# The skip term of a Mamba-2 block seeded into PSUM by VectorE instead of by a diagonal matmul

## The chip, the cores and the metric

The kernel runs on the eight cores of one Trainium2 chip. Each core works alone on one prompt stream of 4096 tokens and four sample streams of 64 tokens; no core waits for another. The metric is the device time of the slowest core in microseconds (us). A core has TensorE for matmuls (PE in the profile, PEld for its weight loads), VectorE (DVE), ScalarE (ACT), GpSimd (POOL) and SyncE (SP), which issues most transfers.

## The reference

One layer of a hybrid encoder. A projection of the normed input gives the columns of a gated MLP branch and of a Mamba-2 branch; both branch outputs go through one output projection, a residual add and a last RMSNorm. The change touches the Mamba-2 branch:

```
y, h_last = ssd_scan(xs, dt, a, bm, cm, h0, chunk)
y = (y + xs * d_skip[:, None]).reshape(bsz, seqlen, D_B)
y = rms_norm(y * jax.nn.silu(z), norm_w)
```

`ssd_scan` is the sum over the tokens of a chunk (a masked, decayed product of C and B, times x) and the contribution of the carried state. `xs * d_skip` is the skip term: 1024 channels, 16 heads of 64 channels, one factor per head.

## The kernel before

The kernel has two phases. The first computes projections, convolution and the gated MLP's activations, and spills them to HBM. The second, which the change touches, walks over 34 tiles of 128 tokens (tiles 0 to 31 are the prompt, 32 and 33 the samples). It is written out by hand: each engine has its own program (`pe_scan`, `act_scan`, `dve_scan`, `pool_scan`, `sp_scan`) that runs in the order of its text, and semaphores join them.

Iteration `t` of the PE program does, in order: `cb(t+1)` (L1464, the product of C and B), `decay(t+1,0)` (L1475), `inner(t,0)`, `decay(t+1,1)`, `out_a(t-1,0)` (L1545, eight matmuls of 512 columns), `decay(t+1,2)` and `decay(t+1,3)`, two `z_block`s (L1454, sixteen matmuls; only for t from 4 to 31, half as wide from 28 on), `inner(t,1)`, `expo(t+1)` (L1487), `out_a(t-1,1)`, `gram(t-1)` (L1535), `state(t)` (L1527) and `out_b(t-1,0)`, `out_b(t-1,1)` (L1554). `inner(t,g)` makes one half (512 channels) of y for the tile: four matmuls with the diagonal matrix `diagD` (L1500, the skip term, which start the sum in bank 0 of `R2`), eight matmuls with the masked decay `Mt` (L1506, the sum over tokens, adding to the same bank), four with the state `hTb` (L1516, into bank 1 of `R2`).

Iteration `t` of the DVE program: `cb_mask(t+1)` (L1737), `y_half(t,0)`, `add_a(t-1,0)` (L1749), `m_half(t+1,0)` (L1743), `y_half(t,1)`, `m_half(t+1,1)`, `add_a(t-1,1)`, `diag(t-1)` (L1763 and L1764, which leave the sum of squares), `state_add(t)` (L1772, twice) and two `add_b(t-1)` (L1756). `y_half` is three instructions of 512 elements a partition: L1725 scales the state's part, L1728 adds it to bank 0 of `R2` in place, L1732 multiplies by silu(z) and writes `bT`; `b_ready` counts the last.

ACT, per iteration: four `lexp(t+1,g)` (L1636, exponentials of the decay matmuls), two `silu_z`, `eexp`, `rstd2(t-1)` (L1657 and L1658, which wait for `diag`), `state_copy(t+1)` (L1651, `hTb`), `final(t-2)` (L1663 to L1667). The decay matmuls use the two banks of `R1` in turn: `decay(t+1,1)` waits for `cb_mask` (`CBm_ready`), `decay(t+1,2)` and `decay(t+1,3)` for the first and the second `lexp` of the same tile (`L_ready`). POOL scales the state (L1829), the x of the state update (L1822) and the output (L1853).

## Time and profile before

| | |
|---|---|
| median of 3 runs | 1275.02 us (1272.77 to 1275.61) |
| the profiled execution's own time | 1276.32 us |
| its span (first to last instruction of the slowest core, core 5) | 1275.2 us |
| spans of the eight cores | 1263.3 to 1275.2 us |
| mean granted TensorE clock, each core | 0.965 to 0.969 |
| PE busy / DVE busy / ACT busy / POOL busy | 1142.2 / 874.4 / 730.8 / 440.9 us |

The rows below are of core 5. Time stands in us from the start of its span. The second phase begins at about 696 us. A busy figure is not a bound: it says how long an engine had an instruction, not who waited for it. In the timeline an instruction that follows another on its engine without a wait starts a little before the other ends, since they are pipelined.

### The profile page before, as it was taken

To read this page: it belongs to the slowest core of one execution; us is meant where nothing else is said; L and a number is where in the kernel's file an instruction comes from. 1 tells how busy PE (TensorE), PEld (TensorE's weight loads), DVE (VectorE), ACT (ScalarE), POOL (GpSimd) and SP (SyncE) were. 2 spreads that over 40 slices of the span, in tenths; PEclk is the share of its full clock that TensorE was granted. 3 is DMA by queue.
4 is the path that set the end of the run, shared out by engine and by line. 5 is a ranking of instruction groups with operands and counts; after the bars stand their busy time and mean duration, and the time that the engine had idled before them with its cause. 6 is when DMAs were issued, how large, how long until landed. Compare 5 with 4: busy or idle time off the path is not lost.

```text
span 1275.2 us, 23786 instructions; the slowest of 8 cores (1263.3 to 1275.2 us)
## 1 busy us (share of the span) xinstructions
PE 1142.2 (90%) x7112; PEld 588.0 (46%) x7112; DVE 874.4 (69%) x1359; ACT 730.8 (57%) x1280; POOL 440.9 (35%) x338
## 2 busy tenths in 40 slices
PE   4857999699999999999969589999999999999865
PEld 3433444244444444444446244555555555555543
DVE  2554887678788787868875468666777677667643
ACT  5244657347373736454635436777777777777532
POOL 4211313214232323224452214444444444445242
PEclk9978999899999999999979789999999999999998
DMA  8999465744535361414472856565656575655332
GB/s 238 165 168 181 122 170 134 145 148 129 162 103 160 101 189 62 145 58 124 126 178 74 256 136 171 144 182 141 185 142 176 153 180 153 157 155 171 104 116 83
DMA packets 211739, 187.70 MB, mean 147 GB/s; under 512 B 83129, under 2 KB 185101, under 8 KB 209502
## 3 DMA queue, kind: packets, MB, share of 16 engines
q1 hardware_dynamic: 195918, 174.64, 48.2%
q0 software_dynamic: 15696, 11.54, 7.8%
q8 instruction: 61, 1.00, 0.3%
q14 instruction: 64, 0.52, 0.2%
HBM read 112.44 MB, written 69.36 MB: 143 GB/s over the span
## 4 chain that ended last, share of the span: by engine, by line
PE 64%; DVE 12%; issue 8%; ACT 6%; DMA 5%; SPq 4%; POOL 1%; DVEq 0%; ACTq 0%; POOLq 0%
PE R L656 15%; PE MO L1554 9%; PE MO L1545 9%; DVE acc L969 7%; PE R L1454 7%; PE R L627 4%; PE R L628 4%; PE R L1475 3%; DMA XF<-xp 2%; PE R L1506 2%; PE R L1516 2%; PE R L1487 1%; PE R L1563 1%; PE R L1527 1%; PE R L1535 1%
## 5 line engine op out<-in xcount | busy, mean ns | idle before, releaser
L969 DVE SCALAR_TENSOR_TENSOR acc<-raw,cst,acc 128x512 f32<-128x512 bf16 (+1 forms) x324 | 280.1, 870 | 73.0 <-ACT raw L796 34.0
L656 PE MATMUL R<-xT,Wx 128*128 128x512 bf16 (+1 forms) x864 | 192.7, 371 | 10.5 <-ACT raw L796 8.7
L1101 POOL TENSOR_TENSOR aTr<-mx,ug 128x512 bf16<-128x512 f32 (+1 forms) x72 | 87.1, 1209 | 325.0 <-DVE mx L1009 324.9
L1853 POOL TENSOR_TENSOR XR<-XR,nf_bc 128x1024 f32<-128x1024 f32 x34 | 80.0, 2354 | 287.2 <-ACT XR L1667 287.2
L656 PE MATMUL R<-xT,Wg 128*128 128x512 bf16 (+1 forms) x576 | 132.0, 373 | 17.4 <-DVE ug L1002 12.4
L656 PE MATMUL R<-xT,Wu 128*128 128x512 bf16 (+1 forms) x576 | 131.0, 371 | 8.3 <-DVE ug L1002 8.3
L1545 PE MATMUL MO<-Wo,aT 128*128 128x512 bf16 x544 | 129.9, 382 | 0.0
L1554 PE MATMUL MO<-Wo,bT 128*128 128x512 bf16 x544 | 124.8, 383 | 0.6 <-DVE XR L1749 0.6
L656 PEld LDWEIGHTS R<-xT,Wx 128*128 128x128 bf16 x864 | 80.8, 98 | 95.0 <-issue 17.8
L788 ACT ACTIVATE acc<-R,cst 128x512 f32<-128x512 f32 (+1 forms) x108 | 81.5, 755 | 72.5 <-PE R L656 69.1
L769 ACT COPY VS<-R 128x1024 f32<-128x1024 f32 x34 | 34.3, 1014 | 147.0 <-PE R L628 147.0
L1725 DVE TENSOR_TENSOR ye<-R,Et 128x512 f32<-128x512 f32 x68 | 47.0, 691 | 101.2 <-PE R L1516 101.2
L627 PE MATMUL R<-Wv,xT 128*128 128x512 bf16 x272 | 104.3, 383 | 9.0 <-DMA xT<-hd 8.7
L628 PE MATMUL R<-Wv,xT 128*128 128x512 bf16 x272 | 104.6, 385 | 0.0
L1454 PE MATMUL R<-xT,Wv 128*128 128x512 bf16 (+1 forms) x480 | 101.6, 365 | 0.0
L656 PEld LDWEIGHTS R<-xT,Wg 128*128 128x128 bf16 x576 | 55.9, 100 | 79.8 <-issue 23.1
L1636 ACT ACTIVATE Mt<-R 128x512 bf16<-128x512 f32 x136 | 73.6, 590 | 28.3 <-PE R L1475 27.7
L656 PEld LDWEIGHTS R<-xT,Wu 128*128 128x128 bf16 x576 | 56.6, 99 | 71.7 <-issue 11.3
L1829 POOL TENSOR_TENSOR hTf<-hTf,cdp 128x1024 f32<-128x1024 f32 x32 | 73.0, 2280 | 28.0 <-ACT hTb L1651 27.6
L1554 PEld LDWEIGHTS MO<-Wo,bT 128*128 128x128 bf16 x544 | 53.2, 98 | 61.1 <-issue 3.8
L1743 DVE TENSOR_TENSOR Mt<-Mt,CBm 128x1024 bf16<-128x1024 bf16 x68 | 69.0, 1016 | 11.2 <-ACT Mt L1636 11.1
L1545 PEld LDWEIGHTS MO<-Wo,aT 128*128 128x128 bf16 x544 | 49.7, 98 | 56.3 <-issue 2.7
(247 smaller groups left out, 2003.3 us busy)
## 6 DMA issues: line engine op xcount, KB each, us to landing
XF<-xp SPq DMA_DIRECT2D x32, 512.0 KB, 5.1
XR<-xp SPq DMA_DIRECT2D x32, 512.0 KB, 4.1
yp<-XR SPq DMA_DIRECT2D x32, 512.0 KB, 2.7
actd<-actb SPq DMA_DIRECT2D x96, 128.0 KB, 1.9
aT<-atd SPq DMA_DIRECT2D x17, 512.0 KB, 4.6
xtd<-xT SPq DMA_DIRECT2D x8, 1024.0 KB, 6.8
atd<-aTr SPq DMA_DIRECT2D x64, 128.0 KB, 3.8
xT<-xtd SPq DMA_DIRECT2D x8, 1024.0 KB, 6.6
```

Of the source, the lines that this page charges most:

```text
L627: nc.tensor.matmul(P[:, 0:512], lhsT=lh, rhs=Wv[:, kk, 0:512], start=(kk == 0), stop=(kk == 7))
L628: ins = nc.tensor.matmul(P[:, 512:1024], lhsT=lh, rhs=Wv[:, kk, 512:1024], start=(kk == 0), stop=(kk == 7))
L656: ins = nc.tensor.matmul(P[:, 0:T], lhsT=W[:, kk, c * 128:(c + 1) * 128], rhs=X[:, kk, 0:T], start=(kk == 0), stop=(kk == 7))
L788: nc.scalar.activation(out=acc[:, p % 3, 0:T], in_=P, func=AF.Identity, scale=cwb[:, p, 3:4], bias=cwb[:, p, 4:5])
L969: ins = nc.vector.scalar_tensor_tensor(out=A, in0=src, scalar=cwb[:, p, k:k + 1], in1=A, op0=ALU.mult, op1=ALU.add)
L1101: aT_ready.inc(nc.gpsimd.tensor_tensor(out=aTr[h % 4][:, 0:T], in0=mx[:, h % 2, 0:T], in1=ug[h % 2][:, 0:T], op=ALU.mult))
L1454: ins = nc.tensor.matmul(B[b][:, 0:T], lhsT=Wz[:, k, zb * 128:(zb + 1) * 128], rhs=xT[xb][:, k, 0:T], start=(k == 0), stop=(k == 7))
L1545: ins = nc.tensor.matmul(O[c], lhsT=aT[f % 2][:, k, 128 * r:128 * r + 128], rhs=Wo[:, k, c * 512:(c + 1) * 512], start=(k == 0), stop=(k = ...
L1554: ins = nc.tensor.matmul(O[c], lhsT=bT[t % 2][:, k, :], rhs=Wo[:, 8 + k, c * 512:(c + 1) * 512], start=(k == 0), stop=(k == 7))
L1636: L_ready.inc(nc.scalar.activation(out=Mt[t % 2][:, 512 * g:512 * g + 512], in_=R1[:, b * 512:b * 512 + 512], func=AF.Exp))
L1829: hdec_ready.inc(nc.gpsimd.tensor_tensor(out=v3(hTf[hf_][:], 64), in0=v3(hTf[hf_][:], 64), in1=cd.unsqueeze(2).to_broadcast([128, 16, 64]) ...
L1853: fin_ready.inc(nc.gpsimd.tensor_tensor(out=XR[(t - 2) % 3][:], in0=XR[(t - 2) % 3][:], in1=nf_bc[:], op=ALU.mult))
```

## The change

The four diagonal matmuls of `inner` stay only for the very first half tile. For the 67 others, a new VectorE function `skipped(t,g)` writes x times its factor as float32 into bank 0 of `R2`, and the matmuls of the sum over tokens add to what stands there. `skipped(t,1)` follows `y_half(t,0)`, which empties the bank, and `skipped(t+1,0)` follows `y_half(t,1)`. PE waits for the new semaphore `dx_ready` where it waited for `b_ready`. `diagD` is built for four blocks, not eight.

```
-        diagD = sb("diagD", (128, 8, 128), BF16)
+        diagD = sb("diagD", (128, 4, 128), BF16)
...
-                pe.wait_ge(*read_Y[0])
-                pe.wait_ge(sel_set, 1)
-                for q in range(4):
-                    k = 4 * g + q
-                    nc.tensor.matmul(R2[:, q * 128:(q + 1) * 128], lhsT=diagD[:, k, :], rhs=xbc[f % 2][:, k, tk], start=(q == 0), stop=False,
-                                     skip_group_check=True)
+                if t == 0 and g == 0:
+                    pe.wait_ge(*read_Y[0])
+                    pe.wait_ge(sel_set, 1)
+                    for q in range(4):
+                        nc.tensor.matmul(R2[:, q * 128:(q + 1) * 128], lhsT=diagD[:, q, :], rhs=xbc[0][:, q, tk], start=(q == 0), stop=False,
+                                         skip_group_check=True)
+                else:
+                    pe.wait_ge(dx_ready, 2 * t + g)
                 pe.wait_ge(M_ready, 2 * t + g + 1)
...
-                read_Y[0] = (b_ready, 2 * t + g + 1)
...
+            def skipped(t, g):
+
+                f, r, k = t // 2, t % 2, 2 * t + g
+                dve.wait_ge(b_ready, k)
+                dve.wait_ge(ld_half[f % 2], 32 * (f // 2 + 1))
+                dx_ready.inc(nc.vector.tensor_tensor(out=v3(R2[:, 0:512], 128), in0=xbc[f % 2][:, 4 * g:4 * g + 4, 128 * r:128 * r + 128],
+                                                     in1=dsk_pp[:, 4 * g:4 * g + 4].unsqueeze(2).to_broadcast([128, 4, 128]), op=ALU.mult))
...
-            for j in range(8):
+            for j in range(4):
                 ins = nc.vector.tensor_scalar(out=diagD[:, j, :], in0=identF[:], scalar1=dsk_pp[:, j:j + 1], scalar2=None, op0=ALU.mult)
...
                 if t < 34:
                     y_half(t, 0)
+                    skipped(t, 1)
                 if t >= 1:
                     add_a(t - 1, 0)
                 if t + 1 < 34:
                     m_half(t + 1, 0)
                 if t < 34:
                     y_half(t, 1)
+                if t + 1 < 34:
+                    skipped(t + 1, 0)
                 if t + 1 < 34:
                     m_half(t + 1, 1)
```

On VectorE, second half of an iteration, before (`XF` and `VS` are the buffers that hold `xbc`, `cst` holds the factors, `R` is PSUM, `MO` the PSUM of the output projection):

```order
L1725 TENSOR_TENSOR ye<-R,Et 128x512 [waits s_yo_full,s_E_ready]
L1728 TENSOR_TENSOR R<-R,ye 128x512 [waits s_yoe_ready,s_yd_full]
L1732 TENSOR_TENSOR bT<-R,xh 128x512 [waits s_ydd_ready]
L1743 TENSOR_TENSOR Mt<-Mt,CBm 128x1024 [waits s_L_ready]
L1749 TENSOR_TENSOR XR<-MO,XR 128x512 [waits s_a_full]
L1763 TENSOR_TENSOR dgj<-R,identF 128x128 [waits s_gram_full,s_diag_ready]
L1764 TENSOR_REDUCE sB<-dgj 128x1 [waits s_dve_own]
```

The same place of the changed program, whose line numbers are 2 to 10 higher:

```order
L1727 TENSOR_TENSOR ye<-R,Et 128x512 [waits s_yo_full,s_E_ready]
L1730 TENSOR_TENSOR R<-R,ye 128x512 [waits s_yoe_ready,s_yd_full]
L1734 TENSOR_TENSOR bT<-R,xh 128x512 [waits s_ydd_ready]
L1742 TENSOR_TENSOR R<-VS,cst 128x512 [waits s_b_ready]
L1753 TENSOR_TENSOR Mt<-Mt,CBm 128x1024 [waits s_L_ready]
L1759 TENSOR_TENSOR XR<-MO,XR 128x512 [waits s_a_full]
L1773 TENSOR_TENSOR dgj<-R,identF 128x128 [waits s_gram_full,s_diag_ready]
L1774 TENSOR_REDUCE sB<-dgj 128x1 [waits s_dve_own]
```

The write stands between the multiplication into `bT`, for whose end it waits, and everything that leads to the sum of squares.

On PE, around `inner(t,1)`, before:

```order
L1454 MATMUL R<-xT,Wv 128x512 x7
L1500 MATMUL R<-XF,diagD 128x128 [waits s_b_ready]
L1500 MATMUL R<-XF,diagD 128x128 x3
L1506 MATMUL R<-Mt,XF 64x128 [waits s_M_ready]
L1506 MATMUL R<-Mt,XF 64x128 x7
```

And in the changed program:

```order
L1455 MATMUL R<-xT,Wv 128x512 x7
L1509 MATMUL R<-Mt,XF 64x128 [waits s_dx_ready,s_M_ready]
L1509 MATMUL R<-Mt,XF 64x128 x7
L1518 MATMUL R<-XF,hTb 128x128 [waits s_yoe_ready,s_hTb_ready]
L1518 MATMUL R<-XF,hTb 128x128 x3
```

The four diagonal matmuls are gone, and the first matmul of the sum over tokens now also waits for the write.

## Rows read from the trace of the kernel before

**Rows 1.** Stretch; busy PE, PEld, DVE, ACT, POOL (instructions); granted clock; DMA.

```profile
792.00:1141.30 349.30, 346.14 (x2394) 178.15 (x2393) 241.22 (x391) 258.31 (x438) 150.10 (x69) 1.00 0.59 160
```

**Rows 2.** Timeline, `cb` of iteration 5 and 28 (start, us, engine, line, idle before).

```profile
792.19 0.27 PE L1464 MATMUL R<-VS 128*128 128x128 bf16 x2
...
1141.32 0.28 PE L1464 MATMUL R<-XF 128*128 128x128 bf16 x2
```

**Rows 3.** Timeline, VectorE from `y_half(22,1)` on, and ACT's answer.

```profile
1058.93 0.69 DVE L1725 TENSOR_TENSOR ye<-R,Et 128x512 f32<-128x512 f32 x1 [2.97 <-PE R L1516]
1059.80 0.70 DVE L1728 TENSOR_TENSOR R<-R,ye 128x512 f32<-128x512 f32 x1 [0.17 <-DVE ye L1725]
1060.60 0.69 DVE L1732 TENSOR_TENSOR bT<-R,HN 128x512 bf16<-128x512 f32 x1
1061.21 0.68 DVE L1743 TENSOR_TENSOR Mt<-Mt,CBm 128x1024 bf16<-128x1024 bf16 x1
1061.81 0.68 DVE L1749 TENSOR_TENSOR XR<-MO,XR 128x512 f32<-128x512 f32 x1
1062.80 0.28 DVE L1764 TENSOR_REDUCE sB<-dgj 128x1 f32<-128x128 f32 x1
1063.17 0.30 ACT L1657 ACTIVATE sB<-sB,cst 128x1 f32<-128x1 f32 x1 [1.58 <-DVE sB L1764]
```

**Rows 4.** Timeline, `lexp` and the PE after it, to `y_half(23,1)`.

```profile
1066.91 0.38 PE L1475 MATMUL R<-XF 128*128 128x512 bf16 x1
...
1067.93 1.06 ACT L1636 ACTIVATE Mt<-R 128x512 bf16<-128x512 f32 x2
...
1068.86 0.65 PE L1475 MATMUL R<-XF 128*128 128x512 bf16 x2
...
1069.35 3.61 PE L1454 MATMUL R<-xT,Wv 128*128 128x512 bf16 x16
...
1072.80 0.39 PE L1500 MATMUL R<-VS,diagD 128*128 128x128 bf16 x4
1073.12 0.41 PE L1506 MATMUL R<-Mt,VS 128*64 128x128 bf16 x8
...
1074.04 0.69 DVE L1725 TENSOR_TENSOR ye<-R,Et 128x512 f32<-128x512 f32 x1 [2.98 <-PE R L1516]
```

**Rows 5.** Timeline, the first half of iteration 23.

```profile
1065.68 0.75 DVE L1756 SCALAR_TENSOR_TENSOR XR<-MO,sB,XR 128x512 f32<-128x512 f32 x1 [0.74 <-PE MO L1554]
1065.74 0.39 PE L1500 MATMUL R<-VS,diagD 128*128 128x128 bf16 x4
...
1066.35 0.41 DVE L1737 CAST CBm<-R 128x256 bf16<-128x256 f32 x1
```

**Rows 6.** Timeline, `m_half` beside GpSimd in iteration 23.

```profile
1069.85 1.22 DVE L1743 TENSOR_TENSOR Mt<-Mt,CBm 128x1024 bf16<-128x1024 bf16 x1
1070.48 2.35 POOL L1829 TENSOR_TENSOR hTf<-hTf,cdp 128x1024 f32<-128x1024 f32 x1
...
1072.79 1.90 POOL L1822 TENSOR_TENSOR xdd<-XF,wdec 128x1024 bf16<-128x1024 bf16 x1
```

**Rows 7.** One line's instructions (min/median/max ns), and the costliest group of the page (busy us, mean ns).

```profile
L1743 DVE TENSOR_TENSOR Mt<-Mt,CBm x68: 678/922/1985, 715.2 to 1215.9; 128x1024 bf16<-128x1024 bf16 x68
...
L969 DVE SCALAR_TENSOR_TENSOR acc<-raw,cst,acc 128x512 f32<-128x512 bf16 (+1 forms) x324 | 280.1, 870 | 73.0 <-ACT raw L796 34.0
```

**Rows 8.** Timeline, places outside the steady stretch: iterations 1, 2 and 33.

```profile
738.06 0.58 PE L1475 MATMUL R<-XF,VS 128*128 128x512 bf16 x1 [12.10 <-DMA XF<-rd]
...
755.04 0.69 DVE L1732 TENSOR_TENSOR bT<-R,xh 128x512 bf16<-128x512 f32 x1 [0.46 <-DVE R L1728]
755.88 0.38 PE L1500 MATMUL R<-VS,diagD 128*128 128x128 bf16 x4 [0.39 <-DVE bT L1732]
...
1243.15 0.38 PE L1500 MATMUL R<-XF,diagD 128*128 128x128 bf16 x4 [0.84 <-DVE bT L1732]
...
1248.68 0.37 PE L1527 MATMUL R<-xdd,XF 64*128 64x512 bf16 x1 [1.76 <-DVE hTf L1772]
```

More of the change, by code:

```diff
@@ L1393, in build_nc @@
         b_ready = sem("b_ready")
+        dx_ready = sem("dx_ready")
         gram_full = sem("gram_full")
```

## The prediction

> **What bounds the kernel now.** I read the busy time by stretch first, then the timeline of single iterations, then followed waits backwards. From iteration 5 to iteration 27 TensorE holds an instruction nearly all the time (346.14 of 349.30 us, at full granted clock), while VectorE is busy for 241.22 us and ScalarE for 258.31 [rows 1]. That looks like a TensorE bound, with 108 us of free VectorE to take work over. The 23 iterations take 1141.32 - 792.19 = 349.13 us, 15.18 each [rows 2], and the undisturbed ones 15.11.
>
> The timeline says something else: there is a closed ring through three engines that has no slack left. It starts where `y_half(22,1)` starts, at 1058.93, and is followed in this way:
> - VectorE runs L1725, L1728, L1732, `m_half`, `add_a` and `diag` one behind the other, and `diag` ends at 1062.80 + 0.28 = 1063.08 [rows 3]: 4.15 us.
> - ScalarE has idled 1.58 us for just this [rows 3]; it starts 0.09 later, at 1063.17, and works through `rstd2`, `state_copy`, `final` and the first two `lexp` with no idle mark in between; the second ends at 1067.93 + 1.06 = 1068.99 [rows 4]: 5.82 us.
> - TensorE's second decay matmul of the pair begins at 1068.86 + 0.65 - 0.38 = 1069.13 [rows 4], 0.14 behind that `lexp`. The next work begins 0.22 after it, at 1069.35. Without a wait the pair would also be 0.22 apart, and the second would begin at 1069.08: TensorE waits only 0.05 us, and a reader of busy shares sees nothing.
> - The two z blocks take 3.45 (1069.35 to 1072.80), the diagonal matmuls 0.32 (to 1073.12), the rest to the start of `y_half(23,1)` 0.92 (1074.04) [rows 4].
> The sum is 4.15 + 0.09 + 5.82 + 0.14 + 0.22 + 3.45 + 0.32 + 0.92 = 15.11 us, the period. So TensorE and the ring are level, within 0.05 us at this point: shortening TensorE alone gains only where it is in the ring, and lengthening VectorE inside it costs in full.
>
> A second place: `decay(t+1,1)` waits for `cb_mask`. That ends at 1066.35 + 0.41 = 1066.76 and the matmul begins at 1066.91 [rows 4, 5]. Its releaser is VectorE behind the end of `out_b`, not TensorE's work in between.
>
> **What is removed.** Eight diagonal matmuls a tile, in two groups of four. From the start of a group to the start of what follows it passes 1073.12 - 1072.80 = 0.32 us [rows 4]. The group of `inner(t,1)` lies in the ring: 0.32 us off. The group of `inner(t,0)`, at 1065.74 [rows 5], lies between `out_b` and the matmul that waits for `cb_mask`; its 0.32 turns into a longer wait there. I take 0 for it. The Trainium skill (TensorE: Matmul & The Clock Gate, section Back-to-back issue gap) gives an isolated gap of about 56 ns for 128 columns; by that a group would be worth an estimated 0.22 us instead of the row's 0.32, and the sum would come out some 3 us higher. I go by the row.
>
> **What is added.** 67 VectorE writes of 512 elements. All 512-element operations around take 0.68 to 0.70 us [rows 3]; this one has both inputs in SBUF and its output in PSUM. I take 0.69. What it does to the order counts more than its duration: it waits for the end of L1732, whose output goes to SBUF. The same relation is L1725 to L1728: 1059.80 - 1058.93 = 0.87. Behind the write `m_half` can start after 0.61, as it now does behind L1732 (1061.21 - 1060.60) [rows 3]. So `skipped(t+1,0)` shifts everything up to `diag` by 0.87 + 0.61 - 0.61 = 0.87 us, and this is inside the ring. Net per iteration: +0.87 - 0.32 = **+0.55 us**.
> Bounds of the write, which the trace does not show: at best it runs at two elements a cycle. 256 elements more cost 0.69 - 0.41 = 0.28 (L1732 against the CAST) [rows 3, 5], so it would take 0.41, the shift would be 0.59 and the net +0.27. At worst it takes the 0.87 of the first phase's 128x512 operation with SBUF inputs [rows 7], the shift is 1.05 and the net +0.73. The factor is float32 and the output too, which is nearest to the plain 0.69.
>
> **Other positions of the write.** `skipped(t,1)` stands behind `y_half(t,0)`. Queued behind it are `add_a`, `m_half(t+1,0)` and then `y_half(t,1)`, before which VectorE idles 2.98 us [rows 4]. 0.87 fits even if it doubles beside GpSimd, as `m_half` does there (1.22 against a minimum of 0.678) [rows 6, 7]. TensorE needs this write only after the z blocks. Cost 0. `add_b` and `cb_mask` move by 0.87 too, but VectorE idles 0.74 before the second `add_b` [rows 5]; about 0.1 is left over, and it lands on TensorE ahead of a wait that has become 0.9 long. Also 0. The four fewer diagonal blocks at the start of the phase lie beside waits: 0.
>
> **Outside the steady stretch.** Iterations 0 and 1 are hidden behind a transfer (12.10 us of waiting) [rows 8]. Iterations 2 and 3 have no z block, and `inner(t,1)` already waits for L1732 (0.39) [rows 8]: it will now wait for the write. Today the matmul behind the group stands at 755.88 + 0.32 = 756.20; the write ends at 755.04 + 0.87 + 0.69, and 0.15 later it is 756.75: +0.55, once. Two turns of the ring up to iteration 4: +1.1. Steady, 23 turns: 23 x 0.55 = 12.65. Iterations 28 to 31, with half z blocks and a little more slack: 4 x 0.5, an estimate. The samples: a turn into iteration 32 at 0.5 (estimate, TensorE partly covers it), the state update at 0.87 and in iteration 33 again the wait for L1732 (0.84, then 1.76 for the state) [rows 8] at 0.55: 1.9.
> Sum: 0.55 + 1.1 + 12.65 + 2.0 + 1.9 = 18.2 us. The profiled execution took 1276.32; that gives 1294.5. It stood 1.3 above the median of the runs shown, so 1293.
>
> **Rivals.**
> A, faster: the shift is absorbed. If the waits that I read as tight (0.09, 0.14) are not the releasers, TensorE is the bound and each group in `inner(t,1)` is a gain: 27 x 0.32 = 8.6 us, 1266. For it: TensorE's 99% [rows 1], and that it waits only 0.05 at `lexp`. Against it: the ring adds up to the period, and ScalarE idles for `diag`. It decides where the shift of VectorE is below 0.32. Chance 0.12.
> B, no change: the write nearly replaces what it saves (shift about 0.32), 1275. It would have to be half as long as the lower bound. Chance 0.04.
> C, slower still: the writes and `m_half` don't share SBUF with GpSimd but wait for it. The write in the first half would wait for the operation ahead of `L1829` (to 1070.48) and `m_half` for L1829 and L1822 (to 1074.69) [rows 6]; with its 0.68 behind, `y_half(t,1)` would start at 1075.4 and not at 1074.04 + 0.55 = 1074.6: another 0.8 in 27 iterations, 22 us, 1315. Against it: `m_half` already runs beside L1829 and takes 1.22, not 2.9. Chance 0.05. The Trainium skill (SBUF — State Buffer, section Who interferes with whom) says that a VectorE instruction with two SBUF inputs contends with a GpSimd instruction that reads SBUF, whoever came first holding the port; rows 6 show the contention in part, not the full block.
> The forecast has 0.79.
>
> **How the numbers follow.** The bounds of the write scale all turns. Low: +0.27 a turn, 23 x 0.27 = 6.2, with the edges about 9 us: 1284. High: +0.73, 16.8, with the edges about 24: 1299. I widen to 1282 and 1302 for the edges, which are estimated; this leaves A, B, C (0.21) outside, nearly what may be. A difference within 0.2% (2.5 us) is about what a measurement of this kernel can't tell from none. Faster 0.12, same 0.04, slower 0.84.
>
> **What would show it.** The write at 0.69 us; the start of L1742 0.87 behind L1734; `diag` 0.87 later behind `y_half(t,1)`; TensorE idle about 0.9 us before the second decay matmul of the pair, released by `lexp`, and 0.3 more before `decay(t+1,1)`; a period near 15.66; ScalarE idle before `rstd2` longer, before `lexp` not. I am wrong if the period falls (A), if the write takes over 1 us in the second half, where GpSimd should be idle, or if the granted clock falls below 1.00 with the new pauses, which nothing in these rows excludes.

## The result, and the profile after

The changed kernel takes 1301.98 us (median of three runs, 1299.24 to 1305.62) against 1273.99 us before (median of four). A fourth run of the changed kernel, 1375.95 us, had one die at a lower granted clock and is left out; with it the median would be 1303.8. The ratio is 1.0221, 95% interval 1.0185 to 1.0257: slower by some 28 us. The forecast was 1293, range 1282 to 1302, so the result lies at the upper edge of the range. The direction and the shift in the ring were right, the size was not: 18.2 us were forecast and the profiled execution lost 29.3 (1305.62 against 1276.32).

Two names for what follows: `skipped(t,1)`, which stands in the first half of an iteration, is the first-half write; `skipped(t+1,0)`, behind `y_half(t,1)`, is the second-half write.

The page of the profile after, its first lines and the head of the chain of waits:

```profile
span 1304.6 us, 23430 instructions; the slowest of 8 cores (1292.9 to 1304.6 us)
...
PE 1142.7 (88%) x6844; PEld 571.0 (44%) x6844; DVE 988.5 (76%) x1422; ACT 729.1 (56%) x1280; POOL 457.2 (35%) x338
...
PE 45%; DVE 21%; issue 14%; ACT 9%; DMA 5%; SPq 4%; DVEq 1%; ACTq 0%; POOL 0%; POOLq 0%
```

TensorE has lost 268 matmuls and is as long busy as before (1142.7 against 1142.2): in the steady stretch 4.6 us less (341.52 below against 346.14), elsewhere more, partly at half clock. VectorE is busy 114 us more; 12.5 of them are `m_half`'s (81.5 us against 69.0), the rest makes 1.5 us a write and not 0.7. That number alone says that something happened which the prediction did not have.

The second phase, cut at the starts of `cb` of iterations 0, 5, 28 and 32 (mean over the eight cores of one profiled execution, us). Here and in the kernels of the experiments the cores differ by at most 0.7 us in the steady stretch and 0.2 in 28 to 31, but by 0.4 to 7.4 us in the first and the last stage, whose means are good to about 1 us (an estimate from that spread):

| | 0 to 4 | 5 to 27 | 28 to 31 | 32 to the end |
|---|---|---|---|---|
| before | 74.0 | 348.9 | 63.6 | 71.1 |
| after | 77.7 | 362.9 | 69.9 | 77.1 |
| difference | +3.7 | +14.0 | +6.3 | +6.0 |
| forecast | +1.65 | +12.65 | +2.0 | +1.9 |

The steady stretch lost nearly what the ring said. The three edges together lost three times what they were given. The first stage is sharper when it is cut once more: iterations 0 and 1 take 33.3 us before and 33.2 after, as forecast, and 2 to 4 take 40.7 us on every core before and 43.7 to 44.8 after. Busy time in the steady stretch of core 2, in the columns of [rows 1]:

```profile
794.80:1157.70 362.90, 341.52 (x2209) 164.63 (x2208) 329.14 (x438) 257.58 (x438) 160.28 (x69) 1.00 0.53 152
```

TensorE now has 21 us without an instruction in this stretch, where it had 3, still at full granted clock; VectorE has gone from 241 to 329 us.

**The ring after.** The timeline of core 2 in one turn, VectorE and ScalarE from `y_half(t,1)` on (start, length, what it waited for), to compare with [rows 3]:

```profile
1056.51 0.69 DVE L1727 TENSOR_TENSOR ye<-R,Et 128x512 f32<-128x512 f32 x1 [0.44 <-PE R L1518]
...
1058.17 0.69 DVE L1734 TENSOR_TENSOR bT<-R,HN 128x512 bf16<-128x512 f32 x1
...
1059.04 0.70 DVE L1742 TENSOR_TENSOR R<-VS,cst 128x512 f32<-128x512 bf16 x1 [0.17 <-DVE bT L1734]
...
1059.65 0.69 DVE L1753 TENSOR_TENSOR Mt<-Mt,CBm 128x1024 bf16<-128x1024 bf16 x1
...
1061.23 0.29 DVE L1774 TENSOR_REDUCE sB<-dgj 128x1 f32<-128x128 f32 x1
...
1061.62 0.29 ACT L1659 ACTIVATE sB<-sB,cst 128x1 f32<-128x1 f32 x1 [2.44 <-DVE sB L1774]
```

The write takes 0.70 us and starts 0.87 behind L1734. `y_half(t,1)` to the end of `diag` is 1061.52 - 1056.51 = 5.01 us; before it was 4.15, so the shift is 0.86, with 0.87 forecast. ScalarE idles 2.44 us for it instead of 1.58. The three second-half writes outside this pattern, in iterations 30, 31 and 32, are a matter of the edges. The rest of the same turn, with the first half of the next iteration:

```profile
1064.51 0.38 PE L1476 MATMUL R<-VS 128*128 128x512 bf16 x1 [0.36 <-DVE CBm L1747]
...
1065.99 0.69 DVE L1734 TENSOR_TENSOR bT<-R,HN 128x512 bf16<-128x512 f32 x1
...
1066.60 2.35 POOL L1866 TENSOR_TENSOR XR<-XR,nf_bc 128x1024 f32<-128x1024 f32 x1 [8.77 <-ACT XR L1669]
1066.79 2.71 DVE L1742 TENSOR_TENSOR R<-VS,cst 128x512 f32<-128x512 bf16 x1
...
1067.08 0.86 PE L1476 MATMUL R<-VS 128*128 128x512 bf16 x2 [0.47 <-ACT Mt L1638]
...
1067.82 3.61 PE L1455 MATMUL R<-xT,Wv 128*128 128x512 bf16 x16
1068.91 2.35 POOL L1842 TENSOR_TENSOR hTf<-hTf,cdp 128x1024 f32<-128x1024 f32 x1
...
1070.01 1.78 DVE L1753 TENSOR_TENSOR Mt<-Mt,CBm 128x1024 bf16<-128x1024 bf16 x1
...
1071.36 0.41 PE L1509 MATMUL R<-Mt,VS 128*64 128x128 bf16 x8
...
1072.28 0.69 DVE L1727 TENSOR_TENSOR ye<-R,Et 128x512 f32<-128x512 f32 x1 [0.48 <-PE R L1518]
```

The period is 1072.28 - 1056.51 = 15.77: 5.01, then 0.10, then 5.94 from L1659 to the second decay matmul (1067.08 + 0.86 - 0.38 = 1067.56; 5.96 before), 0.26, 3.54 for the z blocks, 0.92. Against the forecast 15.66 only the z blocks stick out: from them to the matmul behind it passes 3.54, not the 3.45 + 0.32 of before. The group of diagonal matmuls was worth 0.23 us, not 0.32. TensorE idles 0.36 us before `decay(t+1,1)`, as forecast. Before the pair of decay matmuls it idles 0.47, and the second of them starts 0.48 behind the first instead of 0.22; together that is 0.73 where about 0.9 was forecast.

The second thing in this fence is the first-half write at 1066.79. It takes **2.71 us**; in iterations 5 to 27 of this core it takes 2.30 to 2.80. It begins 0.19 us behind GpSimd's scaling of the output (L1866) and ends 0.55 behind that one's end (1068.95). The 2.98 us that VectorE idled before `y_half(t,1)` [rows 4] have shrunk to 0.48. Here it is still covered, but only just.

**The edges.** From iteration 28 on the z blocks are half as long. The timeline of VectorE in iteration 30 of the kernel before, ahead of `y_half(t,1)`; there is 1.27 us of room, not 2.98 (1.27 to 1.43 in iterations 28 to 31):

```profile
1175.49 0.69 DVE L1725 TENSOR_TENSOR ye<-R,Et 128x512 f32<-128x512 f32 x1 [1.27 <-PE R L1516]
```

And after, in iteration 29, from the first-half write to `y_half(t,1)`:

```profile
1176.72 2.77 DVE L1742 TENSOR_TENSOR R<-XF,cst 128x512 f32<-128x512 bf16 x1
1179.40 0.68 DVE L1759 TENSOR_TENSOR XR<-MO,XR 128x512 f32<-128x512 f32 x1
1180.00 1.78 DVE L1753 TENSOR_TENSOR Mt<-Mt,CBm 128x1024 bf16<-128x1024 bf16 x1
1181.71 0.68 DVE L1727 TENSOR_TENSOR ye<-R,Et 128x512 f32<-128x512 f32 x1
```

No row here has a wait: over this part of the turn VectorE sets the pace, though over the whole of 28 to 31 it is busy for 58.84 of 69.84 us. Where there is no z block at all, TensorE waits for the write in iteration 3 (first fence, PE), and in the samples for what is late behind it (second fence):

```profile
769.88 0.64 PE L1509 MATMUL R<-Mt,VS 128*64 128x128 bf16 x8 [1.87 <-DVE R L1742]
...
771.95 3.59 PE L1547 MATMUL MO<-Wo,aT 128*128 128x512 bf16 x8
```

```profile
1238.86 1.73 DVE L1742 TENSOR_TENSOR R<-XF,cst 128x512 f32<-128x512 bf16 x1
...
1240.51 2.39 DVE L1753 TENSOR_TENSOR Mt<-Mt,CBm 128x1024 bf16<-128x1024 bf16 x1
...
1244.83 1.18 PE L1529 MATMUL R<-xdd,XF 64*128 64x512 bf16 x2 [4.87 <-DVE hTf L1782]
```

The write of 1.73 us in the second fence is a second-half write. The prediction named a second-half write of over 1 us as a sign of being wrong, and here the sign came: the one of iteration 32 takes 1.73 us, those of iterations 30 and 31 take 2.02 and 1.67, all others on this core 0.70.

Behind the pause of 1.87 us the eight matmuls of L1547 take 3.59 us, not 1.89. Busy time of these stretches, the granted clock in the third column from the end:

```profile
764.00:769.80 5.80, 3.09 (x15) 1.00 (x12) 5.42 (x7) 4.30 (x9) 3.07 (x2) 0.95 0.00 0
769.90:776.00 6.10, 6.10 (x35) 3.33 (x36) 5.65 (x8) 1.08 (x2) 3.79 (x2) 0.50 0.51 178
1240.00:1244.80 4.80, 0.00 (x0) 0.00 (x1) 4.70 (x7) 0.50 (x2) 4.80 (x3) 0.88 0.76 218
1244.90:1250.00 5.10, 5.08 (x12) 1.60 (x12) 2.03 (x4) 0.00 (x0) 0.21 (x1) 0.50 0.48 164
```

In the kernel before, 764 to 770 us and 1240 to 1249 us ran at 1.00. It isn't free of such drops: on core 5 the mean granted clock from 1219.3 to 1225.3 us is 0.72. On the mean of the eight cores TensorE's clock stands at 0.50 for 6.8 us of the last stage before (up to the last matmul) and for 15.4 after, and in iterations 2 to 4 for none before and 6.0 after.

### The profile page after: what moved, and what is told of

Same layout as the page of the kernel before. It is cut to its first block, busy times and chain, and to the rows that moved or that the text cites. A ratio compares the mean times of both kernels' runs of the same rounds, so it can differ in the third digit from the quotient of the medians.

```text
span 1304.6 us, 23430 instructions; the slowest of 8 cores (1292.9 to 1304.6 us)
## 1 busy us (share of the span) xinstructions
PE 1142.7 (88%) x6844; PEld 571.0 (44%) x6844; DVE 988.5 (76%) x1422; ACT 729.1 (56%) x1280; POOL 457.2 (35%) x338
## 4 chain that ended last, share of the span: by engine, by line
PE 45%; DVE 21%; issue 14%; ACT 9%; DMA 5%; SPq 4%; DVEq 1%; ACTq 0%; POOL 0%; POOLq 0%
PE R L656 15%; DVE acc L969 7%; PE R L1455 7%; PE R L627 4%; PE R L628 4%; PE MO L1547 3%; PE MO L1556 3%; ACT junkB L1665 2%; PE R L1476 2%; DVE Mt L1753 2%; DMA XF<-xp 2%; DVE XR L1766 1%; DVE XR L1759 1%; DMA xT<-hd 1%; PE R L1565 1%
## 5 line engine op out<-in xcount | busy, mean ns | idle before, releaser
L1866 POOL TENSOR_TENSOR XR<-XR,nf_bc 128x1024 f32<-128x1024 f32 x34 | 81.2, 2387 | 300.6 <-ACT XR L1669 300.6
L1547 PE MATMUL MO<-Wo,aT 128*128 128x512 bf16 x544 | 133.0, 389 | 0.0
L1556 PE MATMUL MO<-Wo,bT 128*128 128x512 bf16 x544 | 127.8, 387 | 1.6 <-DVE XR L1759 1.6
L788 ACT ACTIVATE acc<-R,cst 128x512 f32<-128x512 f32 (+1 forms) x108 | 81.1, 751 | 72.5 <-PE R L656 69.1
L1753 DVE TENSOR_TENSOR Mt<-Mt,CBm 128x1024 bf16<-128x1024 bf16 x68 | 81.5, 1200 | 10.0 <-ACT Mt L1638 9.8
L656 PEld LDWEIGHTS R<-xT,Wu 128*128 128x128 bf16 x576 | 56.8, 99 | 72.4 <-issue 12.5
L1638 ACT ACTIVATE Mt<-R 128x512 bf16<-128x512 f32 x136 | 73.5, 589 | 20.8 <-PE R L1476 16.8
L1842 POOL TENSOR_TENSOR hTf<-hTf,cdp 128x1024 f32<-128x1024 f32 x32 | 73.3, 2290 | 29.1 <-ACT hTb L1653 28.7
L1547 PEld LDWEIGHTS MO<-Wo,aT 128*128 128x128 bf16 x544 | 50.3, 99 | 57.8 <-issue 5.4
L804 ACT ACTIVATE actb<-acc 128x512 bf16<-128x512 f32 (+1 forms) x108 | 65.6, 608 | 13.6 <-DMA actd<-actb 11.4
```

The source lines that it names most:

```text
L656: ins = nc.tensor.matmul(P[:, 0:T], lhsT=W[:, kk, c * 128:(c + 1) * 128], rhs=X[:, kk, 0:T], start=(kk == 0), stop=(kk == 7))
L788: nc.scalar.activation(out=acc[:, p % 3, 0:T], in_=P, func=AF.Identity, scale=cwb[:, p, 3:4], bias=cwb[:, p, 4:5])
L1547: ins = nc.tensor.matmul(O[c], lhsT=aT[f % 2][:, k, 128 * r:128 * r + 128], rhs=Wo[:, k, c * 512:(c + 1) * 512], start=(k == 0), stop=(k = ...
L1556: ins = nc.tensor.matmul(O[c], lhsT=bT[t % 2][:, k, :], rhs=Wo[:, 8 + k, c * 512:(c + 1) * 512], start=(k == 0), stop=(k == 7))
L1638: L_ready.inc(nc.scalar.activation(out=Mt[t % 2][:, 512 * g:512 * g + 512], in_=R1[:, b * 512:b * 512 + 512], func=AF.Exp))
L1753: M_ready.inc(nc.vector.tensor_tensor(out=M3, in0=M3, in1=CBm[t % 2][:, g:g + 1, :].to_broadcast([128, 8, 128]), op=ALU.mult))
```

## The experiments

The theory after the trace had two parts: (1) in the steady stretch the second-half write lies in the ring; (2) at the edges the first-half write waits for GpSimd at the port of SBUF, and nothing hides it. The rival to (1) is the wait for `cb_mask`, which has also grown (0.36), the rival to (2) is the mere length of the write. All stage times below are the means over eight cores, in the order 0 to 4 | 5 to 27 | 28 to 31 | 32 to the end; before is 74.0 | 348.9 | 63.6 | 71.1 and after 77.7 | 362.9 | 69.9 | 77.1.

**write_g0 and write_g1: one write each.** The other half keeps its diagonal matmuls.

```
 # write_g0: only the second-half write, skipped(t+1, 0)
-                    skipped(t, 1)
 # write_g1: only the first-half write, skipped(t, 1)
-                if t + 1 < 34:
-                    skipped(t + 1, 0)
```

> Only the write for the first half of the next tile is kept (behind y_half(t,1), inside the ring); the other half goes back to four diagonal matmuls. Ring theory: the ring has the 0.87 more and gets no 0.32 back, 15.98 a turn, about 368 us for iterations 5 to 28; 28 to 32 about 66.5, since no write meets GpSimd in the first half. Rival, load as such: half the added load, half the effect, about 356 and 66.7.

> Only the write for the second half of the same tile is kept (behind y_half(t,0), outside the ring, beside GpSimd); the other half goes back to four diagonal matmuls. Ring and port theory: the ring loses 0.32, TensorE binds a little below 15.11 unless the blocked write fills the 2.98 us of idle time: 346 to 350 us for iterations 5 to 28; 28 to 32 stays long, 67 to 69, because there the write of 2.7 us has no such room. Rival, load as such: 356 and 66.7.

Measured: write_g0 76.1 | 367.7 | 66.9 | 74.8, run 1301.63; write_g1 76.5 | 344.4 | 65.7 | 72.5, run 1275.33; before, on the same chip, 1275.86. The whole steady loss is the second-half write. The terms can be taken apart: the second-half write alone costs (367.7 - 348.9) / 23 = 0.82 us a turn (forecast 0.87), and taking the diagonal matmuls out of the ring as well gives (367.7 - 362.9) / 23 = 0.21 back (forecast 0.32). write_g1, which takes the same group out and covers its write, gains the same (348.9 - 344.4) / 23 = 0.20 a turn, while its edges lose 2.5, 2.1 and 1.4 us. Both of its stages came out shorter than expected (344.4 for 346 to 350, 65.7 for 67 to 69): without the second-half write the first-half write meets GpSimd at another moment, and its median there is 1.50 to 1.59 us, not 2.7. So one half of the change gains in the middle and loses outside, and the other loses everywhere.

**ts_first: the first-half write with one input in SBUF.** Four operations of 128 elements, with the factor as a scalar of each partition.

```
+                if g == 1:
+                    for q in range(4):
+                        ins = nc.vector.tensor_scalar(out=R2[:, q * 128:(q + 1) * 128], in0=xbc[f % 2][:, 4 + q, 128 * r:128 * r + 128],
+                                                      scalar1=dsk_pp[:, 4 + q:5 + q], scalar2=None, op0=ALU.mult)
+                    dx_ready.inc(ins)
```

> The changed kernel with only the write of the first half (behind y_half(t,0)) made of four instructions of 128 elements, each with one SBUF tensor and a per-partition factor, where the one instruction had two SBUF tensors. Stages of the changed kernel: iterations 5 to 28 in 362.9 us, 28 to 32 in 69.9, from 32 to the end 77.1. Ring and port theory: these four don't wait for GpSimd, so about 1.0 us in all instead of 2.7; the steady stretch stays at 363 (the ring is elsewhere), 28 to 32 falls to about 66, the end by 1 to 3 us, total 5 to 8 us below the changed kernel. Rival, that VectorE's added load as such is what costs: four instructions are more load than one, so no stage gets shorter and the total is the same or 1 to 5 us longer.

Measured: 75.9 | 362.6 | 66.5 | 75.7, run 1297.28. One line's instructions (least, median and longest duration, ns), first after, then ts_first:

```profile
L1742 DVE TENSOR_TENSOR R<-VS,cst x32: 699/841/2808, 746.6 to 1207.7; 128x512 f32<-128x512 bf16 x32
```

```profile
L1744 DVE TENSOR_SCALAR R<-VS,cst x64: 343/345/355, 751.9 to 1200.8; 128x128 f32<-128x128 bf16 x64
```

The four together are longer than the one (4 x 345 ns = 1.38 us against 0.70), but none of them is ever slowed, and 28 to 31 is 3.4 us shorter, the start 1.8, the end 1.4. The steady stretch doesn't move: there the 2.7 us of the first-half write had been covered. The Trainium skill (SBUF — State Buffer, section Who interferes with whom) names the VectorE instruction with two SBUF inputs as the one that contends with GpSimd, whoever came first holding the port; the trace agrees for the write (2.71 against 0.70 us with two inputs, 355 ns at most with one), while `m_half`, at 1.78 us beside a GpSimd operation of 2.35 us, is slowed rather than held.

**after_nofinal and before_nofinal: GpSimd's operation taken away.** Both kernels scale only 8 of 1024 columns of the output, so their output is not the reference's.

```
-  fin_ready.inc(nc.gpsimd.tensor_tensor(out=XR[(t - 2) % 3][:], in0=XR[(t - 2) % 3][:], in1=nf_bc[:], op=ALU.mult))
+  fin_ready.inc(nc.gpsimd.tensor_tensor(out=XR[(t - 2) % 3][:, 0:8], in0=XR[(t - 2) % 3][:, 0:8], in1=nf_bc[:, 0:8], op=ALU.mult))
```

> The changed kernel with GpSimd's last multiplication by norm_f_w done for 8 of 1024 columns only (the output lacks that factor elsewhere), which leaves GpSimd free when the first half's write comes. Port theory: no write takes 2.7 us, most take 0.70, or up to 1.9 where they meet the state's decay, which now comes earlier; iterations 5 to 28 stay at 362 to 364 (the ring), 28 to 32 falls from 69.9 to 66 to 67.5. Rival, that the write is slow for another reason (its operand, PSUM): 2.7 us again and 69.9.

> The kernel before with the same multiplication cut to 8 columns, the base for after_nofinal. Port theory: no stage of the kernel before hangs on it: 348 to 349.5 us for iterations 5 to 28, 63 to 64 for 28 to 32. Rival: if GpSimd's load slows the kernel in general, these fall too.

Measured: after_nofinal 74.4 | 362.9 | 66.4 | 71.3, run 1290.53; before_nofinal 72.0 | 348.9 | 63.3 | 68.1, run 1270.61. The median over all writes is now 701 ns, but that is the second-half ones:

```profile
L1742 DVE TENSOR_TENSOR R<-VS,cst x32: 699/701/2435, 743.2 to 1199.0; 128x512 f32<-128x512 bf16 x32
```

In the steady stretch of core 2 twenty of the 23 first-half writes still take 2.0 to 2.44 us, since the scaling of the state (L1842) now comes earlier and meets them; 1.9 at most had been expected. From 28 to 31 three of four are down to 0.70. The changed kernel's loss against its own counterpart is 2.4 + 14.0 + 3.1 + 3.2 = 22.7 us, with the operation it is 30.0. The 7.3 us between them sit at the edges (1.3, 3.2, 2.8; of these only the 3.2 is sharp) and none in the steady stretch. They are the price of meeting this operation, the half clock behind the pauses included: in iterations 2 to 4 no core of after_nofinal has it. The kernel before gains 2.0, 0.3 and 3.0 us by the same cut, so its ends too hang on this operation, which was not expected.

**mask_late: another result than expected.** `m_half(t+1,1)` behind `diag`, so that the sum of squares no longer waits for it.

```
-                if t + 1 < 34:
-                    m_half(t + 1, 1)
                 if t >= 1:
                     add_a(t - 1, 1)
                     diag(t - 1)
+                if t + 1 < 34:
+                    m_half(t + 1, 1)
```

> The changed kernel with m_half(t+1,1) moved behind diag(t-1) on VectorE; the same instructions, another order. Ring theory: 0.61 us leave the ring, 15.66 becomes 15.05; the first half of VectorE then binds, whose idle time before y_half(t,1) is 0.48 us, so a period of about 15.2 and 349 to 351 us for iterations 5 to 28 (362.9 in the changed kernel). Rival, load of VectorE as such: the load is the same, so 363.

Measured: 78.4 | 363.2 | 69.5 | 74.0, run 1303.43. The steady stretch did not move. The timeline of mask_late, ScalarE behind VectorE:

```profile
1061.88 0.68 DVE L1753 TENSOR_TENSOR Mt<-Mt,CBm 128x1024 bf16<-128x1024 bf16 x1
1062.06 0.29 ACT L1659 ACTIVATE sB<-sB,cst 128x1 f32<-128x1 f32 x1 [1.84 <-DVE sB L1774]
...
1062.48 1.28 DVE L1782 TENSOR_TENSOR hTf<-R,hTf 128x512 f32<-128x512 f32 x2
1063.31 1.22 ACT L1653 CAST hTb<-hTf 128x512 bf16<-128x512 f32 x2 [0.66 <-DVE hTf L1782]
```

`diag` was earlier (ScalarE idles 1.84, not 2.44), and then ScalarE waits 0.66 for `state_add`, which `m_half` has pushed back. The ring has a second strand, `state_add` to `state_copy`, so close behind the first that ScalarE had shown no wait for it; the prediction followed one alone. The next step was therefore to move `m_half` behind both.

**mask_later and write_late: the ring freed.** mask_later puts `m_half(t+1,1)` behind `state_add(t)` and leaves the write where it was; write_late moves only `skipped(t+1,0)` there and leaves `m_half` in place.

```
 # mask_later
                 if t < 34:
                     state_add(t)
+                if t + 1 < 34:
+                    m_half(t + 1, 1)
 # write_late
                 if t < 34:
                     state_add(t)
+                if t + 1 < 34:
+                    skipped(t + 1, 0)
```

> The changed kernel with m_half(t+1,1) behind state_add(t), one place further than in mask_late, which took 363.1 us for iterations 5 to 28 and whose trace shows ScalarE idle 0.66 us before state_copy, released by state_add. Ring theory, mended: the ring runs through state_add as well as through diag, since state_copy stands between rstd2 and lexp; with m_half behind both, 0.61 leaves it, 15.05 a turn, and VectorE's first half (0.48 us idle before y_half(t,1)) binds at about 15.2: 348 to 351 us. Rival, load of VectorE as such or a bound elsewhere: 363 again.

> The changed kernel with the write for the next tile's first half moved from before m_half(t+1,1) to behind state_add(t), out of the ring; nothing else. Ring theory: the ring is 15.11 less 0.32, 14.79, and TensorE and the first half bind as in write_g1: 343 to 346 us for iterations 5 to 28, 28 to 32 in 65 to 66.5, the end 70 to 73; total 1268 to 1280. Rival, load as such: 363, 69.9 and 77, 1300.

Measured: mask_later 76.1 | 349.5 | 66.4 | 73.1, run 1281.63; write_late 76.0 | 344.3 | 65.6 | 73.1, run 1275.88 (before there: 1273.85). With the same instructions the steady stretch of write_late is 18.6 us shorter, more than the 14.0 it had lost: what cost was the place of the write, not its 0.70 us. This also answers the rival to (1): TensorE's wait for `cb_mask` is still there in write_late (6.4 us from 850 to 1100 us, 6.2 in the changed kernel), and its waits for the first `lexp` (6.9 us there) are gone.

**before_mask_later, g1_steady, best1.** The kernel before with `m_half` moved alone; the kernel before with only the first-half write and only in iterations 4 to 27, where it is covered; all 67 writes with the first half as in ts_first and the second half behind `state_add`, `m_half` left in place.

```
 # g1_steady
+                    if 4 <= t < 28:
+                        skipped(t, 1)
 # best1, against the changed kernel, besides the first-half write of ts_first
                 if t < 34:
                     state_add(t)
+                if t + 1 < 34:
+                    skipped(t + 1, 0)
```

> The kernel before with only m_half(t+1,1) moved behind state_add(t). The forecast said that ring and TensorE are level within 0.05 us at the lexp wait. Ring theory: the ring is 14.5, TensorE stays alone, and the period falls by only 0.05 to 0.1: 346.5 to 348 us for iterations 5 to 28 against 348.9; ratio 0.998 to 1.000. Rival, that the ring alone set the period and TensorE had room: 14.5 to 14.8 a turn, 334 to 341 us.

> The write only where it leaves the ring and only where it has room: second half of the same tile (behind y_half(t,0)), iterations 4 to 27; diagonal matmuls everywhere else, and no write in the ring. Ring and port theory: 344.4 us for iterations 5 to 28 as in write_g1 against 348.9 before, and the other stages as before (28 to 32 in 63.6 to 64, the end 70 to 73): 4 to 5 us below the kernel before, ratio 0.996 to 0.997. Rival, that any write in PSUM by VectorE costs: no gain or a loss.

> The changed kernel with both of its costs taken out: the first half's write as four instructions with one SBUF tensor each (as in ts_first), the other behind state_add(t) (as in write_late), in all tiles. Ring and port theory: 343 to 345 us for iterations 5 to 28 (TensorE and its wait for cb_mask bind), 28 to 32 in 62.5 to 64, the end 70 to 73, the start 74 to 76; ratio to the kernel before 0.995 to 0.999. Rival, load as such: slower than before by 1 to 2%.

Measured: before_mask_later 72.2 | 346.9 | 63.2 | 69.9, ratio 0.9963 (0.9950 to 0.9975); g1_steady 74.0 | 343.5 | 63.7 | 70.0, ratio 0.9967 (0.9953 to 0.9981); best1 75.1 | 343.4 | 64.4 | 72.2, ratio 0.9994 (0.9981 to 1.0007). before_mask_later's steady stretch is as expected, 2.0 us shorter, which bears out that ring and TensorE were nearly level; its total fell further than expected, by what the edges gained. g1_steady has the edges of before and the steady stretch of write_g1: where the write is covered, it gains. best1 shows that the two remedies together only bring the change level with the kernel before while the order stays; 28 to 31 took 64.4 us, a little over the 62.5 to 64 expected.

**both_steady: both writes in iterations 4 to 27, and the order mended.** Besides `m_half`, `cb_mask(t+2)` goes ahead of the second `add_b`, since `decay(t+1,1)` waits for it and it stood behind an `add_b` that waits for the last `out_b`.

```
+                if 4 <= t + 1 < 28:
+                    skipped(t + 1, 0)
+                if t + 1 < 34:
+                    m_half(t + 1, 1)
                 if t >= 1:
                     add_b(t - 1, 0)
+                if t + 2 < 33:
+                    cb_mask(t + 2)
+                if t >= 1:
                     add_b(t - 1, 1)
```

> Both halves written by VectorE in iterations 4 to 27, diagonal matmuls elsewhere; the write for the next tile and m_half(t+1,1) behind state_add(t), and cb_mask(t+2) ahead of the second add_b, so that the decay matmul no longer waits behind it. Ring theory: the ring is 14.2 us, and now TensorE's 0.32 in the first half counts as well, since its wait for cb_mask goes: 14.5 to 14.9 a turn, 334 to 343 us for iterations 5 to 28, other stages within 1 us of the kernel before; ratio 0.989 to 0.996. Rival, that VectorE's added load (1.4 us a tile) costs wherever it stands: 349 or more.

Measured: 72.0 | 332.1 | 61.7 | 68.5, 1253.17 us (1249.95 to 1255.61), ratio 0.9831 (0.9811 to 0.9851), below what was expected. Its steady stretch on core 3, in the columns of [rows 1], and two places of its timeline:

```profile
786.90:1119.00 332.10, 331.62 (x2209) 164.64 (x2208) 296.98 (x437) 257.53 (x438) 160.33 (x69) 1.00 0.61 168
```

```profile
1046.88 0.28 PE L1465 MATMUL R<-XF 128*128 128x128 bf16 x2
...
1046.99 0.38 PE L1476 MATMUL R<-XF 128*128 128x512 bf16 x1
...
1047.30 0.41 PE L1510 MATMUL R<-Mt,VS 128*64 128x128 bf16 x8
...
1050.30 3.61 PE L1455 MATMUL R<-xT,Wv 128*128 128x512 bf16 x16
...
1053.84 0.41 PE L1510 MATMUL R<-Mt,VS 128*64 128x128 bf16 x8
```

TensorE is without an instruction for 0.48 of 332.10 us and no row carries a wait: here TensorE is the bound.

**before_reordered, after_reordered, after_r_ts: order against write.** The order of both_steady without any write; with all 67; with all 67 and the first half as in ts_first.

```
 # before_reordered, against the kernel before: the same moves of m_half and cb_mask as in both_steady, no skipped()
 # after_reordered, against the changed kernel
-                if t + 1 < 34:
-                    skipped(t + 1, 0)
...
                 if t < 34:
                     state_add(t)
+                if t + 1 < 34:
+                    skipped(t + 1, 0)
+                if t + 1 < 34:
+                    m_half(t + 1, 1)
```

> The kernel before, all diagonal matmuls kept, with m_half(t+1,1) behind state_add and cb_mask(t+2) ahead of the second add_b: the order of both_steady without any VectorE write. Theory write-and-order (the write only gains once the order has freed the ring; then the eight removed matmuls, 8 x 0.08 = 0.64 us a tile, count nearly in full on a TensorE that is the bound): iterations 5 to 27 at 332.1 + 23 x 0.64 = 347, that is about 346 to 348, run 1268 to 1272. Rival order-alone (the ring was the bound all along and the diagonal matmuls are covered): 332 to 336, run 1253 to 1258, so that both_steady owes nothing to the write. Edges 0 to 5 / 28 to 32 / 32 on at about 72 / 63 / 69 by both.

> The changed kernel, writes in all 67 half tiles, with the order of both_steady (m_half(t+1,1) behind the write and state_add, cb_mask(t+2) ahead of the second add_b). Theory (the steady loss is the place of the write in the ring, the edges are a loss of their own): iterations 5 to 27 at 332 as in both_steady, edges at 75 to 76 / 66 / 73 to 75 as in mask_later instead of 72.0 / 61.7 / 68.5, run 1262 to 1268. Rival (the edges lost only because they inherited the late diag): edges within 1 us of both_steady's, run 1252 to 1256.

> As after_reordered, with the first-half write as four tensor_scalar of 128 elements (one SBUF input each) in place of one tensor_tensor of two SBUF inputs. Theory port (the two-input write waits for GpSimd where it meets it, which costs at the edges and is covered in the steady stretch): 28 to 32 some 2 to 3 us under after_reordered, iterations 0 to 5 1 us or so under it, steady the same within 1 us. Rival (the edges lose by the length and the place of the write, not by the wait for GpSimd): four instructions take 1.05 in place of 0.70, so the edges are equal or up to 1 us longer.

Measured: before_reordered 72.3 | 340.4 | 61.8 | 69.9, 1260.28 us, ratio 0.9905 (0.9881 to 0.9929); after_reordered 75.7 | 332.2 | 62.4 | 71.4, 1254.90 us, ratio 0.9857 (0.9837 to 0.9877); after_r_ts 74.4 | 331.8 | 61.5 | 71.5, 1255.60 us, ratio 0.9856 (0.9831 to 0.9880). before_reordered lies between its two theories and refutes both: of the 16.8 us that both_steady gains in the steady stretch, 8.5 are order and 8.3 the write. Of the 8.5, the move of `m_half` gave 2.0 (346.9) and that of `cb_mask` 6.5. Its rows, the same places as above:

```profile
786.30:1126.50 340.20, 340.05 (x2393) 177.54 (x2391) 240.39 (x391) 257.45 (x437) 150.52 (x69) 1.00 0.60 164
```

```profile
1052.59 0.38 PE L1475 MATMUL R<-XF 128*128 128x512 bf16 x1
...
1052.81 0.39 PE L1500 MATMUL R<-VS,diagD 128*128 128x128 bf16 x4
...
1053.12 0.41 PE L1506 MATMUL R<-Mt,VS 128*64 128x128 bf16 x8
...
1056.08 3.62 PE L1454 MATMUL R<-xT,Wv 128*128 128x512 bf16 x16
...
1059.53 0.39 PE L1500 MATMUL R<-VS,diagD 128*128 128x128 bf16 x4
...
1059.85 0.41 PE L1506 MATMUL R<-Mt,VS 128*64 128x128 bf16 x8
```

From the decay matmul to L1506 it passes 0.53 us here and 0.31 in both_steady; from the z blocks 3.77 here and 3.54 there. A group gives 0.22 and 0.23, not 0.32 and 0.31. The starts in the trace say why. Within a group the diagonal matmuls start 0.056 us apart (the 0.39 us of four are three such steps and the 0.219 of a single one), and 4 x 0.056 = 0.22. The first matmul of the sum over tokens starts 0.149 behind the last diagonal one, 0.093 more than one step. Behind a 512-column matmul it starts 0.309 later, where another follows after 0.216: again 0.093 more. So the 0.09 us belong to the change to L1506, which stays when the group goes. The stretch gives 8.3 / 23 = 0.36 a turn and not 2 x 0.22; most of the rest is in small waits that both_steady has at the decay matmuls and before_reordered has not (0.05 us between the pair, 0.03 behind it).

after_reordered has both_steady's steady stretch and pays 3.7, 0.7 and 2.9 us at the edges for the writes there. It was expected to pay some 4 us from 28 to 31, and its total (1262 to 1268 expected) came out as the rival had it. So the order alone takes back 7.5 us from 28 to 31 (69.9 to 62.4), more than the 6.3 that the change had lost there, with both SBUF inputs kept: in this order the first-half writes of these iterations take 0.88 to 1.79 us (core 2), not up to 2.77. after_r_ts takes back another 0.9 from 28 to 31, less than the 2 to 3 expected; its 1.3 in the first stage lies within the spread of the cores, the last stage did not gain, and between these two kernels' totals there is no difference that can be told. So what the collision with GpSimd costs depends on the order too. What the rest of the edge price is, the place or the length of the writes, was not separated.

**The version that beats both** is both_steady, 1253.17 us: 1.7% below the kernel before and some 49 us below the change as it was made. after_reordered, the change complete and only its order mended, has a ratio of 0.9857 to its own runs of before against 0.9831; the intervals overlap, so the two can't be told apart.

## Why the prediction was wrong

- **The ring** was right in its path and its sums: the shift (0.86 in the timeline, 0.82 by write_g0, forecast 0.87), the 0.70 us of the write (0.69), the wait of ScalarE (2.44). 23 turns lost 14.0 us, forecast 12.65. It lacked a second strand, from `state_add` to `state_copy` (mask_late), which the same write delayed too, so that the sum did not suffer.
- **What is removed** was mis-sized: 0.32 us a group from the row, 0.20 to 0.23 measured. The row was read from the start of the group to the start of what follows, and that holds 0.09 us of the follower's own. This accounts for 23 x 0.09 = 2 us. The prediction gave beside it an estimate of 0.22 by the isolated gap of about 56 ns in the Trainium skill (TensorE: Matmul & The Clock Gate, section Back-to-back issue gap); the trace agrees, with starts 56 ns apart in every group, and for this term the estimate was the better one. The group of `inner(t,0)`, taken as 0, showed at most 0.05 in write_g0 (0.82 against 0.87), and counts only with the order mended.
- **The failed step** is "Other positions of the write": "0.87 fits even if it doubles beside GpSimd", "Cost 0". It did not double, it took up to 2.81 us, four times its length. The 2.98 us of room were read in the steady stretch, where the cost was 0 even so, and taken for every iteration; from 28 to 31 there are 1.27 to 1.43. Without GpSimd's operation (after_nofinal) the edges lose 8.7 us, with it 16.0; the forecast had 5.55. So 7.3 of the missing 11.8 us come with that meeting, 3.2 are edges that were estimated instead of read, 1.3 the steady stretch. ts_first, which takes away the collision of the first-half write alone, gives back 6.6 at the edges. The 7.3 hold for this order; with the order mended they are mostly gone.
- **Rival C** had the right mechanism and the wrong place. Its sentence that the first-half write would wait for the operation ahead of L1829 came true almost to the number. It was dismissed since `m_half` takes 1.22 beside GpSimd; but `m_half` is bfloat16 throughout and meets another operation; which of the two makes the difference was not tested. It was priced at 0.8 us in each of 27 iterations (by their number those from 5 to 31), 22 us. In the steady stretch it cost nothing; from 28 to 31 the 3.2 us that go with GpSimd's operation are just 0.8 each, though by another sum; outside them, where it cost too, it had no price.
- **The clock**, named as a thing that nothing excluded, did fall: to 0.50 behind pauses at the edges, never in the steady stretch (1.00). The kernel before has such drops in its last stage too, but less (6.8 us against 15.4). It is part of the edges' loss; how much of it was not measured apart.
- **Rival A** (TensorE is the bound) fell for this kernel, and holds once the order is mended: then the same removal gains 8.3 us.

## What to carry to other kernels

An engine that shows 99% busy can still be held by a ring through others; add the ring up, and follow every strand that its waiting engine needs, since freeing one of two that are nearly level gains nothing (mask_late). Ask of an added instruction first what stands behind it in its queue and who waits for that: with the second-half write ahead of `m_half` and `diag` the change lost 14 us in the steady stretch, with it behind `state_add` in a mended order the same removal gained 8. And read the room that hides it at the leanest iteration, not at the typical one, with the length that the instruction has when it meets GpSimd.

## What the hardware showed unexpectedly

- A VectorE operation of 512 elements with two SBUF inputs took 2.3 to 2.8 us instead of 0.70 when it met a running GpSimd operation of 2.35 us (the one shown began 0.19 behind it and ended 0.55 behind its end); as four operations of one SBUF input none took over 355 ns.
- A bfloat16 operation of 1024 elements (`m_half`) beside GpSimd took 1.2 to 1.8 us instead of 0.68, 2.39 at most in the changed kernel: slowed, but not held for the whole of the other.
- Behind a pause of 1.87 us and one of 4.87 us TensorE ran for at least 5 to 6 us at a granted clock of 0.50 (1.2 GHz), and a group of eight matmuls took 3.59 instead of 1.89 us: the wait of 1.87 us was followed by 1.70 us more for the same work.
- Four diagonal matmuls of 128 columns started 56 ns apart, and the first matmul of the sum over tokens behind them 93 ns later than one more step would be; it did so behind a 512-column matmul as well. Removing the four gives 0.22 us, not the 0.32 from their start to the next one's.
